# Gated linear units and the first output projection in seven block products

## The edit

The gated units and the first layer's output are made by `fast`; each has its quarter sums. The first layer's output keeps them in memory that the second layer's state space also uses, so that layer's set-up is cut in two: the parameters beside the output, in smaller steps, and the rest (`state_space_begin`) beside the first linear unit of the next layer. The smaller changes: the 16 columns for beta and decay are taken as more columns of the values' unit of block two, the columns of the modulation are turned by transposes and summed on VectorE (one PSUM bank is no longer held throughout), and the band of the window is made in one product instead of 16.

```diff
     def width(self):
+        return self.n + (self.more[1] if self.more else 0)
...
             def turn(n0):
+                aux.take("ada_turn", m, n0)
                 do("ada_turn", m, n0)
                 temps.give("acc", m, n0)
+            def total(n0):
+                do("ada_total", m, n0)
+                aux.give("ada_turn", m, n0)
...
+            yield from params(5, 2)
+            if l == 0:
+                yield from state_space_begin(l)
...
         def glu(l):
+            last = len(jobs) - 1
+            parts = Split(f"glu{l}", HT, lambda r, k, n: xTs[l][:, HT + HT // 2 * r + k:HT + HT // 2 * r + k + n, :], lambda k: [ssm_d.of("yT", l, k)],
+                          [pairs_of(hTs[l][:, 2 * i:2 * i + 2, :]) for i in range(4)], lambda: [full(last, 1)], {})
+            quarter(parts, 0, 4)
+            do("quarter_rest", parts, 0, 4)
...
-                yield from dense(y_dense(HALF + n0, "glu_gate"))
-                yield from dense(y_dense(n0, "glu_out"))
+                yield from fast(y_dense(HALF + n0, "glu_gate"))
+                yield from fast(y_dense(n0, "glu_out"))
...
                 group = open_group([u_job(l, 0)])
                 for q in range(4):
                     load_group(group, q)
+                begin = state_space_begin(l)
                 for q in range(4):
                     run_all(step_group(group, q))
+                    if q:
+                        next(begin, None)
+                run_all(begin)
...
+            parts = Split(f"out{l}", KT, lambda r, k, n: (yaT if r else xT)[:, k:k + n, :], ready, lay[l]["outT"],
+                          lambda: passed("att", l), {})
+            for k in range(0, HT, 4):
+                quarter(parts, k, 4)
+            gated = add_gated(l, d["w_out"][l], None, ready, parts, lay[l]["s3"], [("quarter_rest", parts, k, 4) for k in (0, 4)])
             if l == 0:
-                interleave(add_gated(l, d["w_out"][l], lambda k: xT[:, k, :] if k < HT else yaT[:, k - HT, :], ready),
-                           state_space_params(1), 0.2)
+                interleave(gated, state_space_params(1), 0.6)
...
-        run_all(dense(layer_dense(2, w_two, OFF["ba"], "keep_ba", n=2 * GH)))
...
-        run_all(dense(layer_dense(2, w_two, OFF["vb"], "keep_v2", tokens="blocks")))
+        vb_job = layer_dense(2, w_two, OFF["vb"], "keep_v2", tokens="blocks")
+        vb_job.more = (OFF["ba"], 2 * GH)
+        run_all(dense(vb_job))
+        do("gates")
...
-        interleave(gdn_products(0, 2), make_band(), 1)
+        do("band")
...
+        run_all(gdn_products(0, 2))
...
-                    i = pe.matmul(bank[:, c:c + 1], acc[:, j * P:(j + 1) * P], ones[:, 0:1], start=True, stop=True)
+                    i = pe.transpose(bank[:, j * P:(j + 1) * P], acc[:, j * P:(j + 1) * P], ident)
...
+            def ada_total(m, n0):
+                dve.reduce_sum(mod[:, l, c:c + 4], bank[:, :].rearrange("p (j k) -> p j k", j=4), AX).then_inc(*ada_ready.up("total", m, n0))
...
             def ssm_clear(l):
-                room(passed("att", l - 1))
+                room(passed("out", l - 1))
```

More of the change, by code:

```diff
@@ L219, with width @@
     s3: Any = None
+    more: Any = None
     @property
     def kb(self):
-        return 4 if self.n > 256 else 8
+        return 4 if self.width > 256 else 8
+    @property
+    def width(self):
+        return self.n + (self.more[1] if self.more else 0)
     @property
@@ L314, in build, with ssm_tiles @@
             ssm = ExitStack()
[L315 to L320, removed]
+            def ssm_tiles(*tiles):
+                for name, shape in tiles:
+                    m[name] = sb(f"{name}{l}", [P, *shape], ssm)
+            ssm_tiles(("prm", [4, PAIRS]), ("Bn", [2, PAIRS, GROUP]),
+                      ("CT", [2, PAIRS, GROUP]), ("pw", [5, 2, PAIRS]), ("back", [3, 2, PAIRS]), ("w1", [PAIRS]),
+                      ("w2", [PAIRS]), ("w3", [PAIRS]), ("w4", [PAIRS]), ("r4", [PAIRS]), ("th4", [PAIRS]),
+                      ("cf", [2, PAIRS]), ("tb", [PB, 5, GROUP]), ("tg", [PB, 3, GROUP]))
+            if l:
+                before_states = ExitStack()
+                outT = sb("outT0", [P, 4, HT, 256], before_states)
+                lay[0]["outT"], lay[0]["s3"] = [outT[:, i, :, :] for i in range(4)], Room([sb("s3_out0", [P, HT, P], before_states)])
+                before_states.close()
+            ssm_tiles(("Est", [PB, 2, 2, STEPS, GROUP]),
+                      ("Bst", [PB, 2, 2, STEPS, GROUP]), ("Cst", [PB, 2, 2, 5, GROUP]), ("Em", [PB, 2, P]), ("Tm", [PB, P]))
             m["Ws"] = [sb(f"W{i}_{l}", [P, PB, 2, 4, GROUP], ssm) for i in range(2)]
@@ L626, in modulation @@
                         turn(n0 - 512)
+                    if k == 8 and n0 > blocks[0]:
+                        total(n0 - 512)
             for _ in range(10):
@@ L836, in state_space_params, with params @@
             temps.give("prow", l)
-            for part in range(2):
[L838 to L842, removed]
-                do("ssm_fetch", l, 2 + part)
[L844 to L848, removed]
+            def params(part, stages=1):
+                for stage in range(stages):
+                    do("ssm_params", l, part, stage)
+                    if l:
+                        yield
+                if not l:
+                    yield
+            for part in range(2):
+                yield from params(2 * part, 1 if part else 5)
+                yield from params(2 * part + 1, 1 if part else 5)
+                do("ssm_fetch", l, 2 + part)
+            yield from params(4, 4)
             for i in range(4):
@@ L853, in state_space_params, with state_space_begin @@
                 aux.give("c_turn", l, i)
-            do("ssm_params", l, 5)
-            yield
+                if l:
+                    yield
+            yield from params(5, 2)
+            if l == 0:
+                yield from state_space_begin(l)
+        def state_space_begin(l):
             for name in SCRATCH:
@@ L1083, in ready @@
                 return [taken_d.of("ys", l, k)] if k < HT else [att_d.of("ya", l, k - HT)]
+            parts = Split(f"out{l}", KT, lambda r, k, n: (yaT if r else xT)[:, k:k + n, :], ready, lay[l]["outT"],
[3 more added lines that the diff above has]
+            gated = add_gated(l, d["w_out"][l], None, ready, parts, lay[l]["s3"], [("quarter_rest", parts, k, 4) for k in (0, 4)])
             if l == 0:
-                interleave(add_gated(l, d["w_out"][l], lambda k: xT[:, k, :] if k < HT else yaT[:, k - HT, :], ready),
-                           state_space_params(1), 0.2)
-            else:
[L1088 to L1092, removed]
+                interleave(gated, state_space_params(1), 0.6)
+            else:
+                run_all(gated)
+            do("fence", "out", l)
             finish_behind(2 - 2 * l)
@@ L1100, in build @@
         w_two = d["w_in_2"][0]
[L1102 to L1109, removed]
         def conv_job(h0, which):
@@ L1350, in build @@
             do("quarter_last", h_parts, k, 4)
-        interleave(gdn_products(0, 2), make_band(), 1)
+        aux.take("band")
+        temps.take("band")
+        do("band")
+        aux.give("band")
+        temps.give("band")
+        run_all(gdn_products(0, 2))
         aux.take("gate_sums")
@@ L1465, in mm @@
                     if job.tokens:
-                        i = pe.matmul(bank[:, 0:job.n], job.rhs(k, j), blk[:, k - k0, 0:job.n], start=k == 0, stop=k == job.kt - 1)
+                        i = pe.matmul(bank[:, 0:job.width], job.rhs(k, j), blk[:, k - k0, 0:job.width], start=k == 0, stop=k == job.kt - 1)
                     else:
@@ L1706, in values, with band_ @@
                 t.then_inc(*valued.up(l, h))
[L1708 to L1722, removed]
+            def band_():
+                place = temps.at("band")
+                room(aux.clear("band"))
+                pe.wait_ge(*att_d.of("rel_bias"))
+                pe.matmul(aux.at("band")[:, 0:SW_W], place[0:32, SW_W:SW_W + P], K("hot")[0:32, :], start=True, stop=True).then_inc(
+                    *scored.up("band"))
             def gate_sums():
@@ L1895, in tensor @@
                          c_turn=c_turn, e_turn=e_turn, drive=drive, lags=lags, add_up=add_up, y_turn=y_turn, scores=scores,
-                         w_turn=w_turn, values=values, band=band_, ba_turn=ba_turn, gate_sums=gate_sums, d_decay=d_decay, d_beta=d_beta, d_kk=d_kk,
+                         w_turn=w_turn, values=values, band=band_, gate_sums=gate_sums, d_decay=d_decay, d_beta=d_beta, d_kk=d_kk,
                          d_kq=d_kq, d_kturn=d_kturn, d_vturn=d_vturn, d_first=d_first, d_lo=d_lo, d_join=d_join, d_dm=d_dm, d_w=d_w, d_v=d_v,
@@ L1938, in within_turn, with exp_exact @@
                 dve.tensor_scalar(x, x, PI_SAFE, -PI_SAFE, ALU.min, ALU.max).then_inc(*done[0].up(*done[1:]))
[L1940 to L1948, removed]
-                    tt(o, o, k, M)
[L1950 to L1955, removed]
```

(109 more changed lines are left out.)

37 lines of the change are left out of this document (9 added, 28 removed).

## The program it belongs to

```python
for l in range(2):
    mod = silu(c) @ w_ada[l] + b_ada[l]               # shift, scale, gate
    h = rms_norm(x, norm_g[l]) * (1 + scale) + shift
    u, z_s, q, k, v, z_a = split(h @ w_in[l])         # 2048 -> 6144
    y = gelu(state_space(u))                          # 512 x 1024
    ab = y @ w_glu[l] + b_glu[l]                      # 1024 -> 2048
    y_s = ab[:, :1024] * sigmoid(ab[:, 1024:]) * silu(z_s)
    y_a = diff_attention(rope(q), rope(k), v) * silu(z_a)
    x = x + gate * (concat(y_s, y_a) @ w_out[l])      # 2048 -> 2048
x = rms_norm(x, final_g)
# second block: 16 columns (b_a, a_a) of its w_in give beta and the decay,
# 256 columns (v_b) the values of the windowed attention; rel_bias gives its band
```

## Where the time went without the edit

| what | before |
|---|---|
| median of 3 runs | 4232.0 us |
| profiled execution | 4236.37 us, span 4234.6 us |
| granted TensorE clock, mean | 0.987 of full |
| PE busy | 4106.9 us (97%) |
| VectorE (DVE) busy | 2264.3 us (53%) |
| ScalarE (ACT) busy | 811.7 us (19%) |
| GpSimd (POOL) busy | 498.3 us (12%) |
| chain that ended last | PE 87%, DVE 8%, ACT 2%, DMA 2% |

### One profiled run, no edit

How to read it: one execution, slowest core, us unless ns; L and a number is a source line. 1 busy time by engine, 2 the same in 40 slices (tenths; PEclk the granted TensorE clock), 3 DMA queues, 4 the chain that set the end, 5 groups by cost and what they waited for, 6 DMA issues and landing times.

```text
span 4234.6 us, 41304 instructions
## 1 busy us (share of the span) xinstructions
PE 4106.9 (97%) x16042; PEld 2753.4 (65%) x16042; DVE 2264.3 (53%) x4157; ACT 811.7 (19%) x1481; POOL 498.3 (12%) x816
## 2 busy tenths in 40 slices
PE   6999999999999999999999999999999999999999
PEld 3665544444446555444458757888888888888888
DVE  5666536664523664355656535555555347665643
ACT  2222201132011222011221222222221123320000
POOL 0243111111111332111111000000000011100000
PEclk8999999999999999999999999999999999999999
DMA  9533332434552333324345232121212243424423
GB/s 327 197 120 105 109 127 94 130 110 152 149 168 86 114 105 112 127 92 129 109 144 167 92 123 82 60 75 60 75 60 75 75 131 125 140 87 150 133 95 105
DMA packets 370193, 499.29 MB, mean 118 GB/s; under 512 B 44380, under 2 KB 279119, under 8 KB 369487
## 3 DMA queue, kind: packets, MB, share of 16 engines
q1 hardware_dynamic: 289984, 340.16, 24.8%
q0 software_dynamic: 38608, 125.86, 9.4%
q10 hardware_dynamic: 41406, 30.63, 2.3%
HBM read 462.51 MB, written 34.08 MB: 117 GB/s over the span
## 4 chain that ended last, share of the span: by engine, by line
PE 87%; DVE 8%; ACT 2%; DMA 2%; issue 1%; ACTq 0%; POOL 0%; DVEq 0%; SPq 0%; POOLq 0%
PE bank L108 84%; PE bank L111 2%; DVE tring L123 2%; DVE tring L129 2%; ACT tring L116 1%; DMA side<-in_w_ada 1%; DVE wring L123 1%; DVE bank L123 0%; DVE dring L123 0%; DVE tring L126 0%; ACT L116 0%; DVE dring L126 0%; DVE s_delta L123 0%; DMA yaT<-in_w_ada 0%; ACT L120 0%
## 5 line engine op out<-in xcount | busy, mean ns | idle before, releaser
L108 PE MATMUL bank<-region_b,wring 128*128 128x256 f32 (+2 forms) x4448 | 1322.6, 451 | 5.0 <-ACT region_b L116 3.9
L108 PEld LDWEIGHTS bank<-region_b,wring 128*128 128x128 f32 (+1 forms) x4448 | 829.5, 190 | 409.4 <-issue 330.1
L108 PE MATMUL bank<-region_a,wring 128*128 128x256 f32 (+1 forms) x3232 | 1070.9, 484 | 1.6 <-DVE wring L123 1.6
L108 PEld LDWEIGHTS bank<-region_a,wring 128*128 128x128 f32 x3232 | 604.7, 191 | 384.3 <-issue 338.7
L153 POOL DMA_DIRECT2D side<-in_w_ada x384 | 209.0, 545 | 1306.1 <-DVE tring L129 937.0
L129 DVE SCALAR_TENSOR_TENSOR tring<-side,cact,tring 128x512 f32<-128x512 f32 x360 | 302.9, 841 | 78.2 <-DMA side<-in_w_ada 41.3
L123 DVE TENSOR_TENSOR tring<-bank,tring 128x256 f32<-128x256 f32 (+1 forms) x229 | 101.0, 441 | 317.9 <-PE bank L108 314.8
L108 PE MATMUL bank<-wring,region_b 128*128 128x512 f32 (+1 forms) x640 | 263.5, 568 | 7.2 <-ACT region_b L116 7.2
L123 DVE TENSOR_TENSOR wring<-wring 128x1024 f32<-128x1024 f32 (+1 forms) x213 | 234.8, 1102 | 19.8 <-PE bank L108 10.9
L108 PE MATMUL bank<-wring,region_a 128*128 128x512 f32 x512 | 227.9, 603 | 4.4 <-ACT region_a L116 4.4
L116 ACT ACTIVATE tring<-bank 128x512 f32<-128x512 f32 (+1 forms) x166 | 81.3, 492 | 777.9 <-PE bank L108 470.3
(11 more groups left out here) (285 smaller groups left out, 4312.0 us busy)
## 6 DMA issues: line engine op xcount, KB each, us to landing
wring<-in_w_in SPq DMA_DIRECT2D x180, 1024.0 KB, 5.3
side<-in_w_ada POOLq DMA_DIRECT2D x384, 256.0 KB, 3.2
wring<-in_w_out SPq DMA_DIRECT2D x48, 1024.0 KB, 8.5
yaT<-in_w_ada SPq DMA_DIRECT2D x16, 1024.0 KB, 9.3
wring<-in_w_glu SPq DMA_DIRECT2D x16, 1024.0 KB, 8.1
tring<-x_saved SPq DMA_DIRECT2D x48, 256.0 KB, 2.9
gring<-in_w_ada POOLq DMA_DIRECT2D x43, 256.0 KB, 3.0
SS<-in_w_ada SPq DMA_DIRECT2D x8, 1024.0 KB, 9.5
```

The source lines that it names most:

```text
L108: return self.e.matmul(*a, **k) if self.e else self
```

## Timing with the edit

The edit hardly moved the run time (+0.26%).

The kernel with the change takes 4243.7 us (median of 10 runs, 4238.42 to 4251.83) against 4232.8 us before (10 runs, 4231.37 to 4235.78): the ratio is 1.0026, 95% interval 1.0016 to 1.0035. It is slower by 0.26%, where 4184 us was forecast. The profiled execution takes 4242.76 us, its span is 4240.9 us, and its mean granted clock is 0.980 of full in place of 0.987.

The account below looks back on a forecast made before the run. TensorE was taken as the chain: 68 us removed from it, 20 us given back, mostly to VectorE's load, so 4232 - 68 + 20 = 4184 us, 8 times in 10 between 4164 and 4203.

Parts of the forecast that it names:

- TensorE's work as the sum: Whole change: the products and smaller changes take 68 us off TensorE, all on the chain.
- 27 us expected: First layer's output: 256 products of 0.85 us become 448 of 0.43 us, 218 us to 191, less 27.
- 7 us per layer given back beside the gated units: Gated units: VectorE's added work and thinner filler beside the last heads lose 7 us per layer.
- The gain of 13.6 us per layer: Gated units: TensorE's products fall from 109 us to 95.5 each, less 27 for both layers.
- about 5 us per 12: Gated unit of two tiles: weight sums and folds need about 5 us of VectorE per 12 us of TensorE.
- The terms given back, 14, 4 and 3: Gated units 7 us per layer, start of two quarter-sum sets 4, state set-up behind the output 3: summed as 20 us.
- A price taken by halves: Gated unit on VectorE: each of four weight sums costs half the 1102 ns shape.
- The rival I named: Gated units: each of 112 products waits about 0.75 us for VectorE, 84 us, giving 4248 us; slower had chance 0.02.
- 16-column unit: Block two: its 14.4 us become some 2 as 16 more columns of the values' products, less 12.
- The thinner filler: Beside the last heads: half-length steps thin the filler, some 25 steps left after; within the 7 us lost per layer.
- The set-up in two parts: State set-up now behind the first layer's output: 3 us given back.

## Looking back

### Why the prediction was wrong

The main cause: in seven products the gated units book VectorE, already busy with attention and modulation, for 140 us of 174, and TensorE waits for it (20.6 of its 26.2 idle us in layer 1 end with VectorE). With the gated units alone put back to eight products the kernel took 4192.7 us, 51 us less than with the whole change (4243.7) and 41 less than the kernel before in the same runs (4234.0). The stretch spoken of here runs from the first product with the second half of the values, late in a layer's attention, to the start of the output: 146.2 us in layer 1 before, 174.0 us after. With most of VectorE's load taken out of it (the modulation moved to the outputs; weight sums, folds and quarter sums of the gated units cut to a sixteenth of their width) it took 141.8 us, still in seven products.

- **TensorE's work as the sum.** The forecast took 68 us off TensorE and called all of it time, since TensorE was the chain. The work left: 62.6 us less busy. It held for the first layer's output: 27 us expected, 26.2 measured (230.5 to 204.3 us), since VectorE had room there (88 us busy of 230 before, 144 of 204 after). With the gated units in eight products the same output took 208.4 us, so 22 to 26 us is the fair figure.
- **The step that failed: 7 us per layer given back beside the gated units.** The gain of 13.6 us per layer turned into a loss of 27.8 and 26.5 us, so 41 us per layer were given back. I had seen that VectorE was half booked and that a unit would add about 5 us per 12, and did not finish that sum. In the trace before, VectorE had 77 us in the stretch; eight units add 40 us at the forecast's 5 us, 45 at the measured 5.6, and the quarter sums 5. That makes 122 to 127 us of the 133 that TensorE would need, up to 95%, before the modulation of the next point. That so full an engine comes late for its neighbours is my reading; no run shows at what load it begins. (The terms given back, 14, 4 and 3, also add up to 21 us and not 20; that one microsecond decides nothing.)
- **A term that was missing: the modulation.** Its steps are paced by steps of linear units, not by time. Seven steps per unit in place of four brought 47 of its operations in place of 26, 16 us more of VectorE. With all of the modulation taken out of the stretch, it shortened by 22 and 21 us.
- **A price taken by halves.** I took the weight sum of half the width as half of 1102 ns, 551; it measured 687. "VectorE: DVE Perf Modes" in the Trainium skill, section "The TRN2 errata — SBUF-src ops pay a fixed extra latency per instruction", gives an fp32 sum of two tensors a fixed part and 691 ns at 512 elements; the trace agrees with 687. For VectorE to be the main cause this 4 us per layer did not matter.
- **The clock was left out.** Before, the stretch ran at a clock of 1.00; after, at 0.91 and 0.94. In layer 1, 147.8 us busy at 0.91 hold about 134 us of work at full clock, so by this estimate some 13 of the 41 us are a lower clock and 24 are the added idle time; 4 stay unassigned. With VectorE relieved (modulation moved, sums and folds narrowed) the clock was 0.99. "TensorE: Matmul & The Clock Gate" in the Trainium skill, section "HAM oscillation — how this bites in real kernels", tells of a kernel whose idle gaps return the array to the slow clock again and again; the trace agrees, with 0.91 where TensorE is idle 26.2 us and 1.00 where it is idle 2.4.
- **The rival I named was right in kind, its size was luck.** "Each of the 112 products waits about 0.75 us for VectorE, 4248 us" was my strongest way to slower (112 counts seven products for each of eight units in two layers), and 4243.7 us came. TensorE did wait for VectorE, but not at each product: in layer 1 it stood still 13 times, up to 4.0 us, 26.2 us in all, and the clock made up much of the rest. The rival also left out the miss of the 16-column unit below. It had been given 2 chances in 100.
- **The thinner filler**, which I also named: with filler spread over all of attention the kernel took 4249.6 us, no better. With VectorE relieved, 9 of the 41 us remained, 5.5 of them waits in attention's own chain; whether the short steps cause these is open.
- **The 16-column unit, 12 us expected.** The stretch of block two where it stood shortened by 2.6 us. The band, now one product, had its VectorE copy behind the gates and the last quarter sums, and TensorE waited 10.1 us for it, with the clock at 0.55 behind. With the band made ahead of the gates that wait was 0.8 us, the stretch 11 us shorter and the kernel 4234.4 us. TensorE's waits for ScalarE's squares from the last residual step on rose from 3.3 to 11.0 us, and stayed at 10.7 with the band moved; that the dropped unit had covered them before fits this, but was not tried.
- **The set-up in two parts** did no harm: from the end of the first output to the second layer's attention it takes 519.9 us, 6.7 less than before. How this divides between the smaller steps, the freed PSUM bank and the clock was not tried. The start, the second output and the rest of block two came out 9 us shorter together, which the forecast did not have and no run explains.

### What to carry to other kernels

A product scheme that trades TensorE's work for VectorE's must be priced stretch by stretch: add the new VectorE work, and whatever else is paced by the number of steps, to what VectorE has there, and compare with TensorE's shortened time. Beside the output VectorE had room (88 of 230 us busy before) and the scheme paid nearly in full; beside attention (77 of 146 us busy before) it lost twice what it should have saved. When load is moved away from such a stretch, price the place it goes to as well: the modulation moved to the outputs gave back 28 us of the 44 it had freed.

### What was not expected of the hardware

Short waits can cost TensorE twice. In the gated stretch of layer 1, 24 us of added idle time came with a granted clock of 0.91 over 174 us, by estimate about 13 us more; in block two one wait of 10.1 us was followed by a window of 10 us at 0.55, and without the wait that window showed 1.00. Not every wait did so. The stretch of layer 1 in two parts, up to attention's last product with `v` and behind it:

```profile
881.10:993.00 111.90, 91.93 (x345) 62.60 (x344) 89.67 (x198) 34.29 (x78) 14.71 (x26) 0.86 0.39 118
993.00:1055.10 62.10, 55.83 (x258) 47.35 (x257) 50.35 (x83) 8.47 (x13) 12.90 (x24) 1.00 0.61 196
```

All of the lost clock lies beside attention, where TensorE is idle 20.0 us of 112. Behind it, 6.3 us of idle time in four waits of 1.2 to 2.0 us came with a clock of 1.00.

Narrowing VectorE's operations to a sixteenth of their width did not take their time away in proportion: a weight sum went from 687 to 188 ns, and 72 narrowed operations, 39 us of work when wide, released only 25 us in layer 1.
